# More transposing DMAs and a re-planned mixer in an eight-core encoder layer

## What was changed

The first half's first down projection hands tiles 0 to 6 to transposing DMAs too; the store of one gate row moves behind them in the queue. In the plan, some assumed lengths and the hop after TensorE change; the number of early fills becomes 14 for the first half and 8 for the second, and in the first half a fill that isn't due is not placed at all; the ready time alone (second half), or with half the rank (first half), orders the other engines.

```diff
     def by_dma(hf, s, t):
-        return hf == 1 and s < 2 and t < TPH - 1
+        return (hf, s) != (0, 0) and s < 2 and t < TPH - 1
...
-    LATE_PARTS = 14
+    PACE = [(14, True, 3, 14, 0.5), (8, False, 3, 14, 0.0)]
...
+            self.early, self.held, self.values, self.late, self.weight = PACE[hf]
...
-                step("pe", ("score", s), 0.44, need, 2, 2)
+                step("pe", ("score", s), 0.34 if kind == "A" else 0.42, need, 2, 2)
...
-                step("pe", ("pv", s), 0.29, need, 1)
+                step("pe", ("pv", s), 0.25, need, 1)
...
-            hop = {"pe": 0.15, "act": 0.12, "dve": 0.12, "pool": 0.12, "dma": 1.5}
+            hop = {"pe": 0.28, "act": 0.12, "dve": 0.12, "pool": 0.12, "dma": 1.5}
...
                 if engine != "pe":
-                    return (rank + t, t)
+                    return (rank * self.weight + t, t)
                 s = next_score()
                 if name in self.fills:
                     k = self.fills.index(name)
-                    behind = k < 13 and k + 1 < 14.0 * (s + 1) / self.first[4]
-                    return (1.5 if behind else 3, t)
+                    if s < self.first[4]:
+                        due = k < self.early * (s + 1) / self.first[4]
+                        return (1.5, t) if due else None if self.held else (3, t)
+                    return (1.5 if k < 13 else self.values, t)
...
-        def flip(s, t, read):
+        def flip(hf, s, t, read):
             w.wait_ge(*at(*read))
-            w.wait_ge(*at("scaled", 1, s, t))
+            w.wait_ge(*at("scaled", hf, s, t))
             e.dma_start_transpose(out=HT[:, :, t * 128:(t + 1) * 128],
-                                  in_=XBUF[xbuf_of(s, t)]).then_inc(*landed(*turned(1, s, t)))
+                                  in_=XBUF[xbuf_of(s, t)]).then_inc(*landed(*turned(hf, s, t)))
...
-        gg_store(1)
         for hf in range(2):
-            if hf == 1:
-                for t in range(TPH - 1):
-                    flip(1, t, ("up", 1, 0, len(ORDER[1][0]) - 1))
+            for t in range(TPH - 1):
+                flip(hf, 1, t, ("up", hf, 0, len(ORDER[hf][0]) - 1))
+            if hf == 0:
+                gg_store(1)
```

More of the change, by code:

```diff
@@ L458, in worth @@
                     share = (s - parts_from[0]) / max(1, n - parts_from[0])
-                    behind = s < n and k < (len(self.parts) - LATE_PARTS) * share
-                    if s < n and k >= len(self.parts) - LATE_PARTS + 2:
+                    behind = s < n and k < (len(self.parts) - self.late) * share
+                    if s < n and k >= len(self.parts) - self.late + 2:
                         return None
@@ L1614, in sp_program @@
                 if hf == 0 and t < TPH - 1:
-                    flip(0, t, ("up", 0, 1, len(ORDER[0][1]) - 1))
+                    flip(1, 0, t, ("up", 0, 1, len(ORDER[0][1]) - 1))
                 if hf == 0:
```

## What the kernel has to compute

```python
D_MODEL, BATCH, SEQ, D_FF = 1024, 8, 2048, 2816   # float32 in and out

def sandwich(x, y_fn, g_pre, g_post, shift, scale, gate, weight):
    h = rms_norm(x, g_pre) * (1.0 + scale[:, None, :]) + shift[:, None, :]
    y = rms_norm(y_fn(h), g_post)
    return x + weight * gate[:, None, :] * y

mod = (jax.nn.silu(c) @ w_ada[l] + b_ada[l]).reshape(bsz, N_MOD, D_MODEL)
# ffn:   (silu(h @ w_gate) * (h @ w_up)) @ w_down
# mixer: proj = h @ w_in + b_in, split into qa ka va qb kb vb; chunks of 64
#        A: 8 heads, 2 KV heads, own chunk + 2 back, ALiBi, sinks
#        B: 8 heads, own chunk + 8 back, relative bias
#        y = concat(rms_norm(oa), rms_norm(ob)) @ w_out + b_out
x = sandwich(x, ffn1, ..., mod[:, 0], mod[:, 1], mod[:, 2], 0.5)
x = sandwich(x, mixer, ..., mod[:, 3], mod[:, 4], mod[:, 5], 1.0)
x = sandwich(x, ffn2, ..., mod[:, 6], mod[:, 7], mod[:, 8], 0.5)
```

## Where the time went without the edit

| | |
|---|---|
| fastest run | 1293.65 us |
| profiled execution, its own time | 1296.38 us |
| its span (slowest core, core 3) | 1294.8 us |
| spans of the 8 cores | 1286.9 to 1294.8 us |
| PE (TensorE) / DVE (VectorE) / ACT (ScalarE) / POOL (GpSimd) busy | 94 / 44 / 33 / 16% |
| mean granted TensorE clock, core 3 | 0.987 |
| transposing DMAs from XH, median from issue to landing | 3.1 us (x7) |

### Profiler output for the unedited kernel

The page is one execution under the profiler, slowest core; times in us unless marked ns, Lnnn a source line. Parts: engine busy times, 40 slices in busy tenths (PEclk is TensorE's granted clock), DMA queues, the critical chain, the costliest instruction groups (busy, mean ns, idle before and its releaser), DMA issues.

```text
span 1294.8 us, 19875 instructions; the slowest of 8 cores (1286.9 to 1294.8 us)
## 1 busy us (share of the span) xinstructions
PE 1216.8 (94%) x7187; PEld 582.8 (45%) x7187; DVE 567.4 (44%) x1042; ACT 427.1 (33%) x767; POOL 203.4 (16%) x393
## 2 busy tenths in 40 slices
PE   2699999999998999999999999999999899999997
PEld 1344444444454444444444444444455544444443
DVE  3135624883676655121442121244158666521122
ACT  3232113333466543111432111134266654211111
POOL 3010101331111212011320000011012111201000
PEclk9999999999998999999999999999999899999999
DMA  9996998847362459798678565411714255969411
GB/s 178 170 200 109 162 178 145 149 83 142 54 123 50 86 97 167 114 151 209 178 184 174 107 128 94 82 33 38 134 22 73 57 94 102 158 103 149 96 49 66
DMA packets 46872, 151.68 MB, mean 117 GB/s; under 512 B 18186, under 2 KB 23351, under 8 KB 35128
## 3 DMA queue, kind: packets, MB, share of 16 engines
q0 software_dynamic: 25984, 129.51, 57.1%
q1 hardware_dynamic: 20792, 20.90, 5.7%
HBM read 257.06 MB, written 8.40 MB: 205 GB/s over the span
## 4 chain that ended last, share of the span: by engine, by line
PE 86%; DMA 6%; DVE 3%; ACT 2%; issue 2%; POOL 1%; ACTq 0%; DVEq 0%; another core or an unknown queue 0%; POOLq 0%
PE psall L611 21%; PE psall L587 17%; PE psall L592 17%; PE psall L722 11%; PE psall L680 7%; PE psall L741 4%; DMA RING<-w_gu 3%; PE psall L694 2%; DMA R<-w_adat 2%; PE psall L803 2%; PE psall L776 1%; DMA RING<-w_adat 1%; PE psall L564 1%; ACT R L991 1%; DVE R L1123 1%
## 5 line engine op out<-in xcount | busy, mean ns | idle before, releaser
L611 PE MATMUL psall<-R 128*128 128x512 bf16 x1408 | 305.5, 379 | 0.0
L1136 DVE TENSOR_TENSOR R<-SG,psall 128x512 bf16<-128x512 f32 x136 | 93.3, 687 | 331.3 <-PE psall L592 323.2
L587 PE MATMUL psall<-HT,RING 128*128 128x512 bf16 x928 | 220.9, 381 | 7.5 <-DMA RING<-w_gu 5.5
L592 PE MATMUL psall<-HT,RING 128*128 128x512 bf16 x928 | 219.6, 379 | 0.0
L611 PEld LDWEIGHTS psall<-R 128*128 128x128 bf16 x1408 | 137.6, 98 | 164.7
L906 ACT ACTIVATE SG<-psall 128x512 f32<-128x512 f32 x136 | 81.2, 597 | 362.4 <-PE psall L587 343.6
L722 PE MATMUL psall<-HT,RING 128*128 128x512 bf16 x640 | 148.0, 382 | 1.0 <-DVE HT L1083 1.0
L587 PEld LDWEIGHTS psall<-HT,RING 128*128 128x128 bf16 x928 | 90.9, 98 | 117.5 <-issue 9.3
L592 PEld LDWEIGHTS psall<-HT,RING 128*128 128x128 bf16 x928 | 90.9, 98 | 110.1 <-issue 1.1
L991 ACT ACTIVATE R<-psall 128x1024 bf16<-128x1024 f32 x89 | 89.1, 1023 | 30.1 <-PE psall L776 16.2
L1153 DVE TENSOR_TENSOR XH<-psall,GG 128x1024 f32<-128x1024 f32 x32 | 39.1, 1223 | 132.5 <-ACT SG L917 132.5
(11 more groups left out here) (144 smaller groups left out, 1094.1 us busy)
## 6 DMA issues: line engine op xcount, KB each, us to landing
RING<-w_gu POOLq DMA_DIRECT2D x53, 1024.0 KB, 10.2
R<-w_down POOLq DMA_DIRECT2D x44, 512.0 KB, 17.3
RING<-w_in POOLq DMA_DIRECT2D x10, 1024.0 KB, 9.1
RING<-w_adat POOLq DMA_DIRECT2D x8, 1024.0 KB, 11.6
out<-X SPq DMA_DIRECT2D x16, 512.0 KB, 2.6
R<-w_adat POOLq DMA_DIRECT2D x6, 1024.0 KB, 16.0
R<-w_gu POOLq DMA_DIRECT2D x5, 1024.0 KB, 71.4
X<-x POOLq DMA_DIRECT2D x8, 512.0 KB, 36.4
```

The costliest lines, as they stand in the source:

```text
L587: ins = e.matmul(PS[bG][:], lhsT=rb[:, k, jj * 128:(jj + 1) * 128], rhs=HT[:, k, tb * 512:(tb + 1) * 512], start=(k == 0), stop=(k == 7))
L592: ins = e.matmul(PS[bU][:], lhsT=rb[:, k, 256 + jj * 128:256 + (jj + 1) * 128], rhs=HT[:, k, tb * 512:(tb + 1) * 512], start=(k == 0), sto ...
L611: ins = e.matmul(PS[b0 + hh][:], lhsT=AT[:, t // 4, j, (t % 4) * 128:(t % 4 + 1) * 128], rhs=WD[:, j, hh * 512:(hh + 1) * 512], start=(j = ...
L1136: e.tensor_tensor(out=AT[:, tb, g % 11 * 2 + jj, :], in0=SG[:, i % 2, :], in1=PS[(i % 3) * 2 + 1][:], op=ALU.mult).then_inc(*done("mul", h ...
```

## On the chip

The edit cost 1.4% of the run time.

The changed kernel is slower: 1.0137 of the time before, with a 95% interval of 1.0122 to 1.0153. Its fastest run took 1310.71 us, against 1293.65 us. (Runs in which a die's clock was lower are left out of every time and ratio in this document; the median of the others is 1312.73 us, against 1294.73 us.) So the time stayed within 2% of the old one, but it moved the other way than forecast and lies above the stated range of 1273 to 1297 us.

A forecast was written before the change was run, and what follows sets the result against it. The prediction took TensorE to bound both stages that the change touches: 1293.65 - 5.8 (transposes off TensorE) - 4 (mixers' new plan) = about 1284 us, range 1273 to 1297 us.

The forecast's parts named there:

- its transposes cost 5.8 us there: First half's first down projection: taking seven groups of eight transposes off TensorE cuts 82.10 us to 76.3, gaining 5.8 us.
- the transfers land in 3.1 us: First half's first down projection: transposing DMAs land within a 9.5 us step, so the whole 5.8 us counts as gain.
- two output pairs of slack: First half's first down projection: VectorE, busy 67.66 of 82.10 us, could become the next limit but has this slack.
- the mixers' new plan gains about 4 us: Both mixers: holding early fills back saves a sixth of TensorE's 26.5 us idle time and should raise the clock.
- the strongest way to end slower: Mixers: held fills leave TensorE without work early, and the side engines' new order adds 26 us idle, making 1314 us.

## Looking back

### Why the prediction was wrong

The main cause: in the first half's first down projection, each transposing DMA is issued one microsecond behind a weight load (1 MB, once 512 KB) on the same DMA engines. It lands after 6.9 to 32.4 us, against 3.1 in the second half's same stage. VectorE and ScalarE, in order, stop at the tile that hasn't landed, and TensorE then waits 16.9 us for an output bank and 13.0 us at the mixer's head (on the slowest core). With the transposes alone in the kernel before, the time rose by 2.05%; with seven of the eight adaLN weight loads of this stage cut to 64 of 4096 columns, the median landing fell to 3.2 us, the 16.9 us wait was gone and the stage took 76.08 us; with each weight load issued after its tile's transpose, the median landing fell to 3.1 us and, on the slowest core, no wait for an output bank was above 1.1 us. In the last two of these the store of a gate row stood at its new place, so the store, the third part of the change, did not cause the long wait.

- **That TensorE bounds the stage, and that its transposes cost 5.8 us there: right as a price.** The stage took 76.08 us once the weight loads were out of the way, for 82.10 before and 81.19 with the new plan alone.
- **That the transfers land in 3.1 us, against the 9.5 us that TensorE takes over a tile, so that the whole difference is gained: this step failed.** The 3.1 us was the median of one quiet stage: the second half's first down projection has a DMA share of 0.20, and this stage had 0.70 before the change. Both figures stood in the windows of the kernel before; in the other stage that had such DMAs then, the first half's last down projection, the median was 5.3 us. Here four of the seven landings were longer than 9.5 us, and the stage grew by 12.9 us instead of falling by 5.8. The last transposed tile also had no multiplication left to hide behind: its landing, 9.2 us, came on top of its scaling, 3.9 us late, as the 13.0 us wait at the mixer's head.
- **That VectorE has two output pairs of slack, that is, TensorE can run two tiles ahead of it: not enough.** It waited 23.3 us in one piece for the first transpose, more than the 19 us of multiplication of two tiles could cover. Before the change its longest wait for TensorE's transposes was 1.4 us.
- **That the mixers' new plan gains about 4 us, by less idle time and a higher clock: right.** With the plan alone the kernel took 1292.06 us, 4.6 us less by the medians and 0.43%, or 5.6 us, by the ratio. On core 3 the first mixer gained mostly by the clock (0.97 to 0.99), the second by idle time (15.1 to 12.2 us).
- **That the strongest way to end slower was the plan, with 1314 us: the figure was met by luck.** The plan gained; the transposes lost 26.6 us when alone. The waits that carry the loss are not in the list of waits of the kernel before, so an estimate that only takes idle time away could not have held them.

Two things stay open. The first transpose's 32.4 us are not all turn-taking with the loads: for ten microseconds of them both queues together moved 32 GB/s, against 161 before, and no experiment says why. With 1 KB packets it happened on no core. And no run shows that these transposes pay at all: without the weight traffic the kernel took 1292.53 us, the same as with the plan alone, because 8.1 us of waiting at the mixer's head ate the gain. With a landing of 3.1 us in place of 9.1 that wait would be about 2 us (an estimate from these numbers), so 3 to 4 of the 5 to 6 us gained in the stage might be left. Holding every load back through GpSimd made VectorE wait 15.0 us for GpSimd's roots, so that run, at 1.0048 of the time before, sets no bound.

### What to carry to other kernels

When work moves from a busy engine to a DMA, price the DMA in the stage where it will run: look at that stage's DMA share and at what is issued just ahead of the transfer, not at a median from a quieter stage. A consumer that takes its instructions in order turns one late transfer into a stop of everything behind it, here reads of output banks that had nothing to do with the tile. The last transfer of a stage needs a price of its own, since nothing is left to hide it: here its landing went straight into the wait at the mixer's head. And a wait put into an engine that does other small work, as GpSimd's roots here, moves the delay to that work.

### What the runs showed of the hardware

- A transposing DMA of 128 x 1024 elements took 3.1 us from issue to landing where the DMA share was 0.20, about as long as the 1 MB load beside it when issued one microsecond later (9.1 and 9.1 us), and up to 32.4 us behind several loads.
- Two transposes and the loads together once moved only 32 GB/s for ten microseconds (240 to 250 us, changed kernel), with the engines busy. The transposes alone in the kernel before (37 GB/s from 248 to 256 us) and the run with the last two loads held back (21 GB/s from 240 to 248 us) show the same stretch; the cause is not known.
- The same weight bytes in 1 KB packets instead of 8 KB brought the slowest transpose from 16.5 to 32.7 us down to 13.2 to 14.2 us.
- A gap of 16.9 us cost more than itself: the granted clock was 0.52 from 262 to 266 us, right behind it, and the four tiles behind the gap took 39.8 us instead of 38.0.
